# The high part of the turned hidden rows: from VectorE to ScalarE

**Profiler page.** The page is one execution under the profiler, slowest core; times in us unless marked ns, Lnnn a source line. Parts: engine busy times, 40 slices in busy tenths (PEclk is TensorE's granted clock), DMA queues, the critical chain, the costliest instruction groups (busy, mean ns, idle before and its releaser), DMA issues.

```text
span 1942.9 us, 31552 instructions
## 1 busy us (share of the span) xinstructions
PE 1754.1 (90%) x11747; PEld 1557.2 (80%) x11747; DVE 1090.7 (56%) x1622; ACT 713.2 (37%) x1061; POOL 624.9 (32%) x414
## 2 busy tenths in 40 slices
PE   4999999999999996899689999999999999859990
PEld 1899999988998974677569999998889898647770
DVE  1257785555233246799763777655532232669985
ACT  1333332445100003588653333134520000248872
POOL 2244443332344450111105433333225445111102
PEclk9999999999999998799889999999999999869995
DMA  7428882212355466999763222221225556189974
GB/s 285 98 72 284 301 303 58 74 58 70 119 171 177 155 254 233 338 402 402 294 174 87 61 62 65 62 77 52 74 89 177 162 173 227 69 291 391 402 298 181
DMA packets 260657, 355.65 MB, mean 183 GB/s; under 512 B 45568, under 2 KB 178064, under 8 KB 259504
## 3 DMA queue, kind: packets, MB, share of 16 engines
q1 hardware_dynamic: 231568, 273.58, 42.6%
q10 hardware_dynamic: 21472, 53.04, 7.4%
q0 software_dynamic: 7488, 27.27, 3.7%
HBM read 319.95 MB, written 67.44 MB: 199 GB/s over the span
## 4 chain that ended last, share of the span: by engine, by line
PE 74%; DVE 9%; issue 5%; DMA 4%; ACT 4%; DVEq 2%; POOL 1%; ACTq 1%; POOLq 0%; SPq 0%; PEldq 0%
PE ps L1965 46%; PE ps L2454 6%; PE ps L2045 3%; PE ps L1980 3%; PE ps L2472 2%; DMA raw<-in_w_ada 2%; DVE w_lo L1861 2%; PE ps L1996 2%; PE ps L2248 2%; PE ps L2235 2%; PE ps L2265 2%; DVE xT_lo L1866 1%; PE ps L2031 1%; DVE x L1691 1%; PE ps L2105 1%
## 5 line engine op out<-in xcount | busy, mean ns | idle before, releaser
L838 POOL CAST w_hi<-raw 128x1024 fp32r<-128x1024 f32 (+1 forms) x173 | 168.7, 975 | 799.2 <-PE ps L1965 500.0
L1965 PE MATMUL ps<-hT_hi,w_hi 128*128 128x320 f32 x1728 | 401.1, 313 | 5.0 <-POOL w_lo L840 3.1
L1965 PE MATMUL ps<-hT_lo,w_hi 128*128 128x320 f32 x1728 | 393.6, 309 | 0.0
L1965 PE MATMUL ps<-hT_hi,w_lo 128*128 128x320 f32 x1728 | 393.6, 309 | 0.0
L840 POOL TENSOR_TENSOR w_lo<-raw,w_hi 128x1024 fp32r<-128x1024 f32 (+1 forms) x173 | 370.8, 2143 | 25.0 <-issue 0.2
L1965 PEld LDWEIGHTS ps<-hT_hi,w_hi 128*128 128x128 f32 x1728 | 287.0, 188 | 13.3 <-issue 5.8
L1965 PEld LDWEIGHTS ps<-hT_hi,w_lo 128*128 128x128 f32 x1728 | 289.0, 188 | 0.0
L1965 PEld LDWEIGHTS ps<-hT_lo,w_hi 128*128 128x128 f32 x1728 | 289.0, 188 | 0.0
L871 POOL DMA_INDIRECT xg<-h_scratch,sidx x32 | 50.8, 1587 | 353.5 <-PE ps L2445 217.3
L1185 ACT ACTIVATE sg<-ps 128x640 f32<-128x640 f32 x32 | 22.5, 704 | 337.7 <-PE ps L1965 310.5
L1861 DVE TENSOR_TENSOR w_lo<-raw_more,w_hi 128x1024 fp32r<-128x1024 f32 x80 | 96.3, 1220 | 8.2 <-ACT w_hi L1250 7.3
(11 more groups left out here) (341 smaller groups left out, 3237.1 us busy)
## 6 DMA issues: line engine op xcount, KB each, us to landing
raw<-in_w_in SPq DMA_DIRECT2D x104, 512.0 KB, 4.4
raw<-in_w_ada SPq DMA_DIRECT2D x90, 512.0 KB, 6.8
expert_scratch<-in_zeros SPq DMA_DIRECT2D x16, 2048.0 KB, 10.5
raw<-in_w_exp_down SPq DMA_DIRECT2D x36, 512.0 KB, 11.6
raw_more<-in_w_exp_gate SPq DMA_DIRECT2D x68, 256.0 KB, 8.0
raw_more<-in_w_exp_up SPq DMA_DIRECT2D x68, 256.0 KB, 10.4
expert_scratch<-yo ACTq DMA_DIRECT2D x32, 512.0 KB, 6.6
raw<-in_w_exp_gate SPq DMA_DIRECT2D x60, 256.0 KB, 8.6
```

The source lines that it names most:

```text
L838: nc.gpsimd.tensor_copy(hi[:, 0:n], raw[:, slot, 0:n])
L1965: ins = mm(ps[0:m, 2 * b + c, 0:HT], w[:, k * m:(k + 1) * m], act_pair[h][:, chunk0 + k, HT * c:HT * (c + 1)], start=(k == 0 and i == 0), ...
```

**Starting point.**

| | before |
|---|---|
| time, median of 3 (lowest to highest) | 1945.17 us (1940.12 to 1946.32) |
| the profiled execution: its time, its span | 1944.8 us, 1942.9 us |
| TensorE matmul busy | 1754.1 us (90%) |
| VectorE busy | 1090.7 us (56%) |
| ScalarE busy | 713.2 us (37%) |
| of 860 to 940 us (expert stage, first layer), 80 us: TensorE / VectorE / ScalarE busy | 77.89 / 75.38 / 66.42 us |

**Reference program.**

```python
def hier_moe(h, w_rg, b_rg, w_re, b_re, w_eg, w_eu, w_ed):
    ...
    hid = jax.nn.silu(jnp.einsum("td,edf->tef", t, w_eg)) * jnp.einsum("td,edf->tef", t, w_eu)
    y = jnp.einsum("tef,efd->td", hid * gate[..., None].astype(hid.dtype), w_ed)
    return y.reshape(B, L, D)
```

**Modification.** ScalarE makes `hidT_hi`, the high part of the turned hidden rows, straight from PSUM, between its second and third cast of weights in a step and ahead of the copy of the earlier expert's result; a new semaphore, `r_Hhi`, tells VectorE, which only makes `hidT_lo`. Two drains of VectorE go with its cast.

```diff
+        r_Hhi = sem("hidT_hi_ready")
...
@@ ScalarE
+                    def turned_hidden(turn, e):
+
+                        act.wait_ge(r_HT, SET + g * NE + turn * 2 + e + 1)
+                        nc.scalar.copy(hidT_hi[:, e % 2, :, :], ps[:, 6, 256 * (e % 2):256 * (e % 2) + 256].rearrange("p (k n) -> p k n", k=2)).then_inc(r_Hhi, 1)
+
...
                         for j in (u + 2, u + 3):
                             half(turn, j)
+                        turned_hidden(turn, i - 1)
                         if not first:
                             result(turn, i - 2)
                         for j in (u + 4, u + 5, u + 6):
...
                     def epilogue():
+                        turned_hidden(NE // 2 - 1, 1)
                         result(NE // 2 - 1, 0)
                         result(NE // 2 - 1, 1)
...
@@ VectorE
                     def turned_hidden(turn, e):
                         src = ps[:, 6, 256 * (e % 2):256 * (e % 2) + 256].rearrange("p (k n) -> p k n", k=2)
-                        dve.drain()
-                        dve.wait_ge(r_HT, SET + g * NE + turn * 2 + e + 1)
-                        V.tensor_copy(hidT_hi[:, e % 2, :, :], src)
-                        dve.drain()
+                        dve.wait_ge(r_Hhi, SET + g * NE + turn * 2 + e + 1)
                         V.tensor_tensor(hidT_lo[:, e % 2, :, :], src, hidT_hi[:, e % 2, :, :].bitcast(F32), ALU.subtract).then_inc(r_hT, 1)
```

**Effect.** Run time stayed within half a per cent, up by 0.21%.

The changed kernel takes 1948.39 us (median of 20 executions, 1943.35 to 1953.08) and the kernel before 1944.62 us (median of 20, 1940.12 to 1947.59). The ratio is 1.0021, with a 95% interval of 1.0011 to 1.0031: slower by 0.21%, which is 2 to 6 us. The profiled execution of the changed kernel has a span of 1951.2 us, so it is one of its longer ones. Spans are not compared here; steps are.

What follows compares the result with a forecast made beforehand. The prediction took a two-step loop of waits through TensorE, ScalarE and VectorE as the bound; 0.32 us added there meant 0.16 us per step, 4.8 us over 30 steps, giving 1950 us, range 1940 to 1955.

Steps and rivals of the forecast that it cites:

- taking a cast and two drains off VectorE: Expert stage, VectorE just ahead of 885.63: removes about 0.5 us outside the loop, where VectorE will now wait for ScalarE.
- ScalarE's cast would fall into the two-step loop: ScalarE, between TensorE's end and the cast at 884.55: an added cast inside the loop, taken as 0.32 us.
- The 0.04 us for a semaphore: ScalarE's added cast: a little for the semaphore, on top of the silu's 0.28 us, to give 0.32 us.
- no link of that loop had slack: TensorE's down product, ScalarE's casts, copy-out and store issue, VectorE's subtractions, TensorE again: 20 us over two steps, without slack.
- 30 steps at 0.16 us: Expert stage of both layers: each step grows by 0.16 us, over 30 steps 4.8 us, about 0.25%.
- TensorE's gap would grow from 0.27 to 0.43 us: TensorE's wait in each step for the subtraction of the turned rows: from 0.27 to some 0.43 us.
- The way to the other side: If VectorE alone set the pace, TensorE's gap could close: 30 x 0.27 = 8 us, 1937 us; chance of faster 0.20.

**Why the prediction was right.**

The prediction was 1950 us, a slowdown of 4.8 us, with a range of 1940 to 1955 us. Measured were 1948.39 us against 1944.62 us, a slowdown of 3.8 us (2 to 6). The range says little, since it holds the time of the kernel before as well; the mechanism and its size per step are what the runs bear out.

The main cause: ScalarE's added cast of 128x256 elements, 0.37 us long, stands between the end of an expert's down product and ScalarE's next cast of weights, and that stretch belongs to a loop of waits which covers two steps. It puts everything behind it off by 0.27 us, the loop goes from 20.01 to 20.25 us, and a step from 10.00 to 10.12 or 10.15 us. With the cast on ScalarE alone, VectorE left as it was, steps took 10.12 us and the kernel 1951.11 against 1944.89 us; with VectorE relieved alone, steps stayed at 10.00 us and the kernel took 1945.12 us. So the loss in the steps is ScalarE's, and the work taken off VectorE was worth nothing.

Point by point:

- *That taking a cast and two drains off VectorE would gain nothing, though it was busy for 75.38 of 80 us.* Right. In the changed kernel VectorE waits 0.87 us at that place for ScalarE. The Trainium skill, page "Perfetto Trace Analysis", section "Identifying the Most-Contended Engine", ranks VectorE, ScalarE and GpSimd by occupancy (TensorE and DMA by other measures) and advises to optimize the most-contended engine first. Among these three that is VectorE here, at 94%, and relieving it gained nothing: 10.00 us per step with and without its cast.
- *That ScalarE's cast would fall into the two-step loop and cost 0.32 us there.* The mechanism was right, the size a little high: 0.27 us between its start and the next instruction's. The 0.04 us for a semaphore was not needed, since the wait for the transposes ended while the cast before it still ran.
- *That no link of that loop had slack, and that it set the pace.* Incomplete: it did not set the pace alone. A second loop, closed within one step, holds the same 10.00 us: 24 gate and up products, the silu, the last unit's cast, its subtraction, the subtraction of the turned rows. In every second step VectorE's own list is as long too: in the kernel before VectorE is at work on the low part of the hidden rows until 885.64 us, ScalarE's cast ends at 885.61, and the next subtraction starts at 885.63. With the two-step loop shortened by issuing the result's store after the next cast (that cast then starts 0.92 us after the copy-out does, in place of 1.66 us, in the changed kernel), steps stayed at 10.00 us in both kernels, and the times were 1945.43 us for the changed kernel and 1944.05 us for the kernel before. Only when VectorE also subtracted the turned rows ahead of the last unit, which takes the last unit out of the one-step loop, did steps get shorter. The two loops were almost equal, 20.01 us for two steps against 10.00 us for one. That is why 0.24 of the added 0.27 us showed in the loop, and why shortening the two-step loop gained nothing.
- *30 steps at 0.16 us.* Mis-sized in terms that partly cancel, so that the sum comes within 1 us of the measured slowdown is in part luck. 26 steps, 13 in each layer, grew, by 0.13 us on average (3.5 us). The first two of a layer have another limit: TensorE runs part of their products at the lower of its two clock levels (granted clock 0.50), and its 24 gate and up products take 8.08 and 8.60 us in place of 5.80. And the end of the stage, which the sum left out, adds 0.4 us in each layer, as the last but one copy-out waits behind the new cast there.
- *That TensorE's gap would grow from 0.27 to 0.43 us.* It grew to 0.35 and 0.41 us in two steps in succession.
- *The way to the other side, a gain of 8 us if VectorE set the pace.* It did not set the pace alone in this kernel. It does where both loops are shortened: with the store's issue later and the turned rows subtracted first, the kernel before took 9.84 us per step, and the changed kernel 9.49 us, with TensorE busy all the time, until the weights came late. The times were 1943.58 and 1940.09 us, against 1944.15 us of the kernel before in those runs.

**What to carry to other kernels.**

An engine that is 94% busy need not be the one to relieve. Follow the chain of waits until it comes back to the same instruction, divide the length of that loop by the steps it covers, and look for the other loops: work taken from an engine outside the longest loop becomes idle time there, and work put inside it is paid, divided by the steps that the loop spans (0.27 us on two steps here, 0.13 us per step). Where two loops are equally long, shortening one gains nothing while lengthening it costs at once (shown here for the two-step loop; the one-step loop was not changed alone), so the next one is best found before the first is cut.

**What the runs showed of the hardware.**

Memory lies close behind the compute here. From 860 to 940 us all kernels moved 400 to 402 GB/s, whether their steps took 10.12 us, 10.00 us, or (with the store's issue later and the turned rows subtracted first) 9.49 us and then 10.42 us. So memory gave no more when steps were shorter, and it seems that weights loaded ahead hid this until they ran out. A step needs six units of 512 KB, and 512 KB each for the expert's rows and its result, 4.19 MB, which at 402 GB/s is 10.43 us; the steps that waited for weights took 10.42 us. By this count a gain from here on would have to come from fewer bytes or from a longer lead; neither was run. The Trainium skill, page "DMA: Bandwidth & Descriptors", section "Bandwidth", gives 425 GB/s for a 16 MB load into SBUF by a single core; the 400 to 403 GB/s here, with stores and gathers among the loads, are a little below that.

ScalarE's small copies are cheap: 0.37 us for 256 elements per partition from PSUM, of which 0.27 us keep the next instruction back, and 1.02 us for 1024. The Trainium skill, page "ScalarE: Activation LUTs", section "Rules for kernel authors", budgets about 0.3 us for an ACTIVATE with a bias operand per partition, and 0.83 ns per element; for 256 elements that is an estimated 0.51 us. The program gives this cast no bias, so the figure is for another form, and the trace's 0.37 us is what counts.
